# A state-space scan over pairs of time steps, and a last product by seven block products in place of eight

## The diff under test

The scan runs over pairs of time steps: two steps are stacked on the partitions, the recurrence has 256 steps, and the direct part (`direct`) gives what a step adds within its own pair. The rotation tables are made by VectorE beside the scan and no longer go to DRAM and back; inputs and outputs of the scan are rearranged by DMAs inside SBUF. The two small products are done in plain float32 and no longer in split parts. The subtractions for `w_lo` stand earlier among VectorE's instructions of that stage.

The last product takes each half of the columns as a 2 x 2 block product in Strassen's form with 7 products and 15 sums (Winograd's): four sums of the activations (`sums_of`), four of the weights (`turned`, five operations a contraction step, since one is made twice), and the rest on the results (`mix`, `take_first_half`, the ends of the halves, and additions by GpSimd). Weights come in quarters of 256 KB in a ring of 12, 112 in all, the first 8 blocks of a half with 3 quarters each and the next 8 with 4. The two parts of the summed activations are made between the first blocks (`SPLIT_AT`). The core of the diff, with removed lines left out:

```diff
...
+def block_at(n):
+    half, second, k = n // (2 * HALF_K), n // HALF_K % 2, n % HALF_K
+    return half, second, k
+def quarter_at(n):
+    half, second, k = block_at(n)
+    return half * 7 * HALF_K + (3 * HALF_K + 4 * k if second else 3 * k)
...
+        def ring(g):
+            return (LAST_UNIT + g // 4) % SLOTS, slice(g % 4 * 512, g % 4 * 512 + 512)
...
+            def load_quarter(g, k, col):
+                if g < RING:
+                    sp.wait_ge(tile_done, tiles_through(LAST_UNIT - SLOTS + g // 4))
+                else:
+                    sp.wait_ge(q_done, 2 * (g - RING + 1))
+                slot, part = ring(g)
+                sp.dma_start(w_raw[:, slot, part], w_out_v[:, k, col:col + 512]).then_inc(q_loaded[g % RING], 16)
...
+            def bu_of(T):
+                if T == 0:
+                    pe.wait_ge(b_w_done, 2)
+                elif T >= 2:
+                    pe.wait_ge(bu_used, T - 1)
+                pe.wait_ge(u_moved[T % 2], 64 * (T // 2 + 1))
+                into = [bank[:, :] for bank in (pair_bank, turn_bank)[T % 2]]
+                for r, b in ((0, 0), (0, 1), (1, 0), (1, 1)):
+                    rows = slice(64 * b, 64 * b + 64)
+                    last = nc.tensor.matmul(into[b][:, r * HALVES:(r + 1) * HALVES], b_w[rows, r, T, :], u_turn[rows, T % 2, :],
+                                            start=True, stop=True)
+                    last.then_inc(bu_done, 1)
+            def y_of(T):
+                pe.wait_ge(x_ready, T + 1)
+                if T == 0:
+                    pe.wait_ge(direct_ready, 2)
+                if T >= 2:
+                    pe.wait_ge(y_copied, T - 1)
+                blocks = [(b, par_, slice(64 * b + 32 * par_, 64 * b + 32 * par_ + 32)) for b in range(2) for par_ in range(2)]
+                for b, par_, here in blocks:
+                    nc.tensor.matmul(sum_bank[T % 2][here, 0:HALVES], direct[:, T, here], u_turn[:, T % 2, :], start=True, stop=False)
+                for r in range(2):
+                    for b, par_, here in blocks:
+                        last = nc.tensor.matmul(sum_bank[T % 2][here, 0:HALVES], (c_lam, c_w)[par_][:, r, 2 * T + b, :],
+                                                x_ri[:, r, b, par_:par_ + HALVES], start=False, stop=(r == 1))
                         if r == 1:
                             last.then_inc(y_done, 1)
...
             for n in range(PAIRS + QUADS):
                 name, i = ("merge0", n) if n < PAIRS else ("ssmgate", n - PAIRS)
...
+                if n % 2 == 1 and n // 2 < TILES:
+                    bu_of(n // 2)
+                if n % 2 == 1 and 1 <= n // 2 <= TILES:
+                    y_of(n // 2 - 1)
+                project(name, h_hi, h_lo, KD)(UNIT0[name] + i, i)
...
+            def block_product(bank, g, m_hi, m_lo, start, stop):
+                slot, part = ring(g)
+                nc.tensor.matmul(bank[:, :], m_hi, w_hi[:, slot, part], start=start, stop=False)
+                nc.tensor.matmul(bank[:, :], m_hi, w_lo[:, slot, part], start=False, stop=False)
+                return nc.tensor.matmul(bank[:, :], m_lo, w_hi[:, slot, part], start=False, stop=stop)
+            def first_pass(n, i, tb):
+                half, _, k = block_at(n)
+                hi, lo = sums12(k)
+                this, that = slice(tb * P, tb * P + P), slice((2 + tb) * P, (2 + tb) * P + P)
+                bank, m_hi, m_lo = ((a_banks, ya_r[:, k, that], ya_r[:, k, this]), (c_banks, hi[:, this], lo[:, this]),
+                                    (b_banks, hi[:, that], lo[:, that]))[i]
+                if half == 1 and k == 0:
+                    pe.wait_ge(bank_taken, (4, 6, 8)[i])
+                return block_product(bank[tb], quarter_at(n) + i, m_hi, m_lo, k == 0, k == HALF_K - 1)
+            def second_pass(n, i, tb):
+                half, _, k = block_at(n)
+                this, that = slice(tb * P, tb * P + P), slice((2 + tb) * P, (2 + tb) * P + P)
+                row = HALF_K + k
+                bank, m_hi, m_lo = ((d_banks, act_hi[:, row, that], ya_r[:, row, that]), (a_banks, act_hi[:, row, this], ya_r[:, row, this]),
+                                    (c_banks, act_lo[:, k, that], act_lo[:, row, that]), (b_banks, act_lo[:, k, this], act_lo[:, row, this]))[i]
+                if k == 0:
+                    if i == 0 and half == 1:
+                        pe.wait_ge(bank_taken, 2)
+                    if i >= 1:
+                        pe.wait_ge((p1_saved, u4_made, u2_made)[i - 1], 2 * half + 2)
+                return block_product(bank[tb], quarter_at(n) + i, m_hi, m_lo, k == 0, k == HALF_K - 1)
+            for n in range(BLOCKS - 2):
+                half, second, k = block_at(n)
+                if n == 0:
+                    pe.wait_ge(tile_free, TILE0["out"])
                 if half == 0:
...
+                    pe.wait_ge(m_low, SPLIT_ORDER.index((second, k)) + 1)
+                for i in range(4 if second else 3):
+                    pe.wait_ge(q_split, quarter_at(n) + i + 1)
+                    for tb in range(2):
+                        (second_pass if second else first_pass)(n, i, tb).then_inc(q_done, 1)
+            for tb in range(2):
+                for n in (BLOCKS - 2, BLOCKS - 1):
+                    pe.wait_ge(q_split, quarter_at(n) + 4)
+                    for i in LAST_ORDER:
+                        second_pass(n, i, tb).then_inc(q_done, 1)
...
+            def high_of_quarters(n):
+                second = block_at(n)[1]
+                for i in range(4 if second else 3):
+                    g = quarter_at(n) + i
+                    slot, part = ring(g)
+                    made = ((3, 0, 0, 1) if second else (0, 1, 2))[i]
+                    if made:
+                        act.wait_ge(t_made, turned_at(n) + made)
+                    else:
+                        act.wait_ge(q_loaded[g % RING], 16 * (g // RING + 1))
+                    nc.scalar.activation(w_hi[:, slot, part], w_raw[:, slot, part], ACT.Copy).then_inc(q_high, 1)
...
+                last = v.tensor_copy(b_w[:, r, 4:8, :].rearrange("p t n -> p (t n)"), (pair_bank, turn_bank)[r][1][:, :])
+            last.then_inc(b_w_done, 1)
+            link(v.memset(x_ri[:, :, :, 0:1], 0.0))
+            made = make_e(0)
+            low_through(UNIT0["merge0"] + 2)
+            for T in range(TILES):
+                n = 2 * T + 1
+                br, bi = (wide[1 + T % 2][:, :, r * HALVES:(r + 1) * HALVES] for r in range(2))
+                dve.wait_ge(v_step, made)
+                dve.wait_ge(bu_done, 4 * T + 4)
+                v.tensor_tensor(two(p0), br, two(er), ALU.mult)
+                v.tensor_tensor(two(p1), bi, two(ei), ALU.mult)
+                v.tensor_tensor(two(p2), bi, two(er), ALU.mult)
+                v.tensor_tensor(two(p3), br, two(ei), ALU.mult).then_inc(bu_used, 1)
+                merge_gate(n - 1)
+                dve.wait_ge(bu_used, T + 1)
                 v.tensor_tensor(zr, p0, p1, ALU.add)
                 a = mark(v.tensor_tensor(zi, p2, p3, ALU.subtract))
...
+                low_through(UNIT0["merge0"] + n + 1)
                 dve.wait_ge(v_step, a)
...
+                for z_ in (zr, zi):
+                    for b in range(2):
+                        mag2 = p_(AR)[:, 2 * T + b:2 * T + b + 1].to_broadcast([P, HALVES])
+                        part = z_[:, b * HALVES:(b + 1) * HALVES]
+                        last = v.tensor_tensor_scan(part, mag2, part, 0.0, ALU.mult, ALU.add)
+                    if z_ is zr:
+                        a = mark(last)
+                b = mark(last)
                 dve.wait_ge(v_step, a)
                 v.tensor_tensor(p1, zr, er, ALU.mult)
                 dve.wait_ge(v_step, b)
                 a = mark(v.tensor_tensor(p3, zi, ei, ALU.mult))
                 v.tensor_tensor(p0, zr, ei, ALU.mult)
                 b = mark(v.tensor_tensor(p2, zi, er, ALU.mult))
...
+                if T:
+                    dve.wait_ge(y_done, 4 * T)
                 dve.wait_ge(v_step, a)
...
+                v.tensor_tensor(x_ri[:, 0, :, 1:HALVES + 1], two(p1), two(p3), ALU.subtract)
                 dve.wait_ge(v_step, b)
...
+                v.tensor_tensor(x_ri[:, 1, :, 1:HALVES + 1], two(p0), two(p2), ALU.add).then_inc(x_ready, 1)
+                dve.wait_ge(x_ready, T + 1)
+                if T + 1 < TILES:
+                    made = make_e(T + 1)
+                low_through(UNIT0["merge0"] + n + 2)
+                merge_gate(n)
...
+            def sums_of(k):
+                a11, a21, a12, a22 = (ya[:, k + HALF_K * j, HALVES * i:HALVES * i + HALVES] for j in range(2) for i in range(2))
+                s1, s2, s3, s4 = (yb[:, k + HALF_K * j, HALVES * i:HALVES * i + HALVES] for j in range(2) for i in range(2))
+                v.tensor_tensor(s3, a11, a21, ALU.subtract)
+                link(v.tensor_tensor(s1, a21, a22, ALU.add))
```

(173 more changed lines are left out.)

600 lines of the change are left out of this document (297 added, 303 removed).

## The program it belongs to

```python
def s5_ssm(u, a_re, a_im, log_dt, b_re, b_im, c_re, c_im, d_skip):
    ...
    bu_re = jnp.einsum("blgc,gpc->blgp", ug, bb_re)
    bu_im = jnp.einsum("blgc,gpc->blgp", ug, bb_im)
    ...
    _, _, x_re, x_im = lax.associative_scan(s5_combine, (a_full_re, a_full_im, bu_re, bu_im), axis=1)
    y = (jnp.einsum("blgp,gcp->blgc", x_re, c_re.astype(jnp.float32))
         - jnp.einsum("blgp,gcp->blgc", x_im, c_im.astype(jnp.float32))
         + d_skip.astype(jnp.float32) * ug)
...
    gates = jax.nn.sigmoid(merge + b_merge).reshape(bsz, l, N_BRANCH, D_MODEL)
    mixed = gates[:, :, 0] * y_a + gates[:, :, 1] * y_b
    return x + mixed @ w_out
```

## The kernel as it stood

| what | value |
|---|---|
| median of three runs | 1188.05 us |
| the profiled execution, its time / its span | 1186.81 us / 1185.0 us |
| TensorE matmul busy | 1158.0 us (98%) |
| VectorE busy | 752.5 us (64%) |
| ScalarE busy | 403.4 us (34%) |
| GpSimd busy | 11.8 us (1%) |
| mean DMA rate | 114 GB/s |
| TensorE's granted clock, mean | 0.998 |

### Its profile

How to read it: one execution, slowest core, us unless ns; L and a number is a source line. 1 busy time by engine, 2 the same in 40 slices (tenths; PEclk the granted TensorE clock), 3 DMA queues, 4 the chain that set the end, 5 groups by cost and what they waited for, 6 DMA issues and landing times.

```text
span 1185.0 us, 13271 instructions
## 1 busy us (share of the span) xinstructions
PE 1158.0 (98%) x5357; PEld 949.8 (80%) x5357; DVE 752.5 (64%) x1317; ACT 403.4 (34%) x526; POOL 11.8 (1%) x12
## 2 busy tenths in 40 slices
PE   5999999999999999999999999999999999999997
PEld 4999888888777788887777777788888888887886
DVE  5887568999777778628999999443133343423324
ACT  7423243332376543332222323233222223313114
POOL 3000000000000000000000000000000000000000
PEclk9999999999999999999999999999999999999999
DMA  7444323223332237443433443332443343245223
GB/s 248 107 107 108 106 72 101 77 76 103 98 115 90 72 98 216 131 137 110 139 107 107 137 130 90 106 103 76 107 107 87 92 107 104 77 169 219 78 101 142
DMA packets 171885, 134.86 MB, mean 114 GB/s; under 512 B 10968, under 2 KB 158768, under 8 KB 170672
## 3 DMA queue, kind: packets, MB, share of 16 engines
q1 hardware_dynamic: 162912, 124.73, 36.1%
q10 hardware_dynamic: 8912, 9.29, 2.2%
HBM read 121.42 MB, written 12.58 MB: 113 GB/s over the span
## 4 chain that ended last, share of the span: by engine, by line
PE 83%; DVE 13%; DMA 1%; ACT 1%; issue 1%; SPq 0%; DVEq 0%; ACTq 0%
PE bank L405 21%; PE bank L407 20%; PE bank L406 20%; PE bank L655 5%; PE bank L657 5%; PE bank L656 5%; DVE w_lo L992 3%; DVE score L1097 2%; DVE small L1096 2%; PE bank L557 1%; PE bank L597 1%; PE bank L538 1%; DVE score L1085 1%; DMA xt<-in_x 1%; PE bank L547 1%
## 5 line engine op out<-in xcount | busy, mean ns | idle before, releaser
L405 PE MATMUL bank<-act_hi,w_hi 128*128 128x512 f32 (+1 forms) x1088 | 422.5, 388 | 2.6 <-DVE w_lo L992 2.6
L406 PE MATMUL bank<-act_lo,w_hi 128*128 128x512 f32 (+1 forms) x1088 | 416.9, 383 | 0.0
L407 PE MATMUL bank<-act_hi,w_lo 128*128 128x512 f32 (+1 forms) x1088 | 416.9, 383 | 0.0
L992 DVE TENSOR_TENSOR w_lo<-w_raw,w_hi 128x2048 fp32r<-128x2048 f32 x96 | 219.6, 2288 | 177.9 <-ACT w_hi L703 177.0
L703 ACT ACTIVATE w_hi<-w_raw 128x2048 fp32r<-128x2048 f32 (+1 forms) x97 | 184.8, 1905 | 184.1 <-DMA w_raw<-in_w_out 104.9
L405 PEld LDWEIGHTS bank<-act_hi,w_hi 128*128 128x128 f32 x1088 | 204.4, 188 | 48.5 <-issue 9.6
L407 PEld LDWEIGHTS bank<-act_hi,w_lo 128*128 128x128 f32 x1088 | 204.3, 188 | 38.5
L406 PEld LDWEIGHTS bank<-act_lo,w_hi 128*128 128x128 f32 x1088 | 204.5, 188 | 34.7
L655 PE MATMUL bank<-w_hi,act_hi 128*128 128x512 f32 x192 | 74.7, 389 | 0.0
L656 PE MATMUL bank<-w_lo,act_hi 128*128 128x512 f32 x192 | 74.7, 389 | 0.0
L657 PE MATMUL bank<-w_hi,act_lo 128*128 128x512 f32 x192 | 74.7, 389 | 0.0
(11 more groups left out here) (249 smaller groups left out, 1300.9 us busy)
## 6 DMA issues: line engine op xcount, KB each, us to landing
w_raw<-in_w_in SPq DMA_DIRECT2D x68, 1024.0 KB, 5.6
w_raw<-in_w_out SPq DMA_DIRECT2D x16, 1024.0 KB, 5.5
e_tables<-e_made ACTq DMA_DIRECT2D x16, 512.0 KB, 2.9
w_raw<-in_w_att_out SPq DMA_DIRECT2D x8, 1024.0 KB, 5.9
e_tab<-e_tables SPq DMA_DIRECT2D x16, 512.0 KB, 6.5
xt<-in_x SPq DMA_DIRECT2D x4, 1024.0 KB, 8.1
w_raw<-in_w_ssm_out SPq DMA_DIRECT2D x4, 1024.0 KB, 5.0
res<-in_x SPq DMA_DIRECT2D x4, 1024.0 KB, 11.7
```

Source lines behind the costliest of these rows:

```text
L405: nc.tensor.matmul(out_ap, wh, x_hi[k], start=(j == 0), stop=False)
L406: nc.tensor.matmul(out_ap, wh, x_lo[k], start=False, stop=False)
L407: last = nc.tensor.matmul(out_ap, wl, x_hi[k], start=False, stop=(j == n - 1))
L992: v.tensor_tensor(w_lo[:, u % SLOTS, :], w_raw[:, u % SLOTS, :], w_hi[:, u % SLOTS, :].bitcast(F32), ALU.subtract).then_inc(split_done, 1)
```

## Forecast, written ahead of the run

TensorE was taken to bound both changed stages, with VectorE setting the pace at the last product's start. Terms: -21.8 + 13 + 5 + 4 - 5.5 + 1 = -4.3 us, so 1184 us, range 1169 to 1199 us.

## Timing with the edit

The kernel now needs 1.5% more time.

The kernel takes 1205.70 us (1205.01 to 1207.05) where it took 1187.84 us: a ratio of 1.0151, interval 1.0134 to 1.0169. The forecast was 1184 us (1169 to 1199). The profiled execution of the change has a span of 1203.2 us, against 1185.0 us.

A forecast was written before the change was run, and what follows sets the result against it.

The forecast's parts named there:

- The 21.8 us on TensorE: Last product: seven products for eight take 768 matmuls to 672, 96 x 0.227 = 21.8 us less on TensorE.
- VectorE's price of an operation: Last product: a 512-wide VectorE operation costs 0.60 us among independent ones, 0.72 us when the next waits for it.
- VectorE's work up to the end of the first mixing: Start of last product: 24 quarter splits, about 16 weight sums, 11 activation splits, last gate and sums, about 48 us.
- The scan's gain: Small products in `merge0` 5.5 us less over eight in plain float32; setting up the scan adds about 1 us.
- The rival of the forecast: ScalarE-VectorE round trip slows every four-quarter block, about 1 us in each of 16: near 1200 us; slower by over 0.2%: 0.35.
- the second term: Last product: TensorE waits for VectorE again at the second `mix` and the change of halves, about 5 us.
- The first term: Last product, start to end of first `mix`: VectorE about 48 us, TensorE 34 us, so TensorE idles some 13 us.
- The end: After the last matmuls: more VectorE work before the store, growing by about 4 us.

## Review

### Why the prediction was wrong

**The main cause.** Strassen's form with seven block products relieves TensorE, which was busy throughout, and gives work to VectorE, which then sets the pace. TensorE does 96 matmuls fewer, 21.8 us, but each contraction step of a half needs seven quarters split and five weight sums on VectorE, whose busy time in the last product goes from 65 to 165 us. With the 80 weight sums left out, and with them ScalarE's waits for these sums, the kernel took 1176.6 us, 29.1 us less than the 1205.7 us of the change: that is more than the 25.9 us that the new product costs against the old one with the same scan (1179.8 us). How much of it is VectorE's time and how much the chain from the sum over ScalarE's high part to VectorE's low part is not shown, since both went together. In the change TensorE's stage has 31.9 us of holes (idle time between matmuls) and 6.0 us of slow clock, and what follows the last matmul is 8.3 us longer; less the 21.8 us, that is 24.4 of the 25.9 us. Even with the sums for nothing the new product is only 3.2 us faster than the old one.

**What held.** The 21.8 us on TensorE: 672 matmuls at 0.227 us are 152.5 us, and with the weight sums left out the stage came down to 161 us. VectorE's price of an operation: 0.60 us in a row, and 0.79 us linked where 0.72 us was forecast. VectorE's work up to the end of the first mixing, the sums of finished products that TensorE needs before it can go on: 48 us forecast, 47.7 us measured (from 995.76 to 1049.53 us, less 6.1 us in which it stood); in part that is luck, as the forecast counted 24 quarters and 16 sums where the trace has 26 and 18. The scan's gain held in direction: 4.5 us forecast, 8.1 us measured. Its two small products take 2.50 us for every two units of merge gates where they took 3.43 us, and the period of two units is 24.48 us where it was 25.69 us. The rival of the forecast was that the round trip between ScalarE and VectorE makes every block of four quarters slower than TensorE. It did not come about as such: a block takes VectorE 5.39 us, against 24 x 0.227 = 5.44 us on TensorE. But VectorE stands 0.70 us for ScalarE in each of the 16, and that is the reserve it lacks.

**What failed is the size of the waits in the last product.** The forecast put 13 us up to the end of the first mixing (by its own 48 us of VectorE and 34 us of TensorE rather 14 us) and 5 us behind it, for the second mixing and the change to the second half of the columns, and priced them as plain waits. The holes are 16.4 us up to there and 15.5 us behind it, and what the waits do to the clock adds 6.0 us. The larger miss is the second term: 3.5 us at the second mixing, 4.5 us at the change of halves, and 6.6 us in the last two blocks, for which the forecast had no term. The first term is nearly right where the order of the loads, named below, was changed: there the holes up to the first mixing are 12.4 us. The balance of 5.39 against 5.44 us leaves VectorE no way to catch up, so what delays it delays TensorE; three such delays were not seen beforehand:

- GpSimd's additions. The diff showed them and the forecast did not price them. While they run, VectorE's sums and splits take 1.5 us and more for 0.6 us; a block takes 10.8 us, once in each half. Left out, the kernel took 1200.4 us, 5.3 us less. The Trainium skill ("SBUF — State Buffer", section "SBUF: two separate sides") says that a VectorE operation with two SBUF inputs and a GpSimd operation that reads SBUF contend for a shared port pair. The trace agrees: operations with one input in PSUM ran at 0.6 us beside the same additions (two in 1.28 us at 1047.06 us), those with two in SBUF at 1.5 us.
- The order of the load queue. It stood 11.9 us for the last activation split before it issued the residual loads, with the next weights behind them, and VectorE stood 4.7 us for these. With the residual loads two blocks later the kernel took 1200.4 us, 5.35 us less.
- VectorE's multiplications by the final gain, put among its work for the last two blocks: without them the kernel took 1203.2 us, 2.5 us less.

With all three removed the kernel took 1190.9 us, so together they are 14.8 of the 25.9 us. But that is still 3 us over the kernel before and 11 us over the old product with the new scan: the new product loses without them too, as the holes that are left, 21.2 us, use up the 21.8 us that were saved. Some of these holes come from the order of the work: at each mixing TensorE waits for ScalarE's copy of a finished product, 5.4 and 2.4 us here, 4.3 and 2.4 us in the change. The copy stands behind the next block's high parts on ScalarE. No run moved it, and VectorE's first mixing, behind the same block's low parts, ended 2.4 us after the copy, so whether an earlier copy would gain is open.

**The slow clock** was no term of the forecast. After waits of 4.3 us and more the granted clock was 0.50, which is 1.2 of 2.4 GHz, and a 512-column matmul followed the last by 0.43 us. The Trainium skill ("TensorE: Matmul & The Clock Gate", section "Wait — 56ns, not 53.3ns?") has 426.7 ns from start to start for 512 columns at 1.2 GHz; the trace agrees. With the residual loads two blocks later, a wait of 2.3 us was also followed by a stretch at 0.50. The wait of 4.3 us that ended at 1047.28 us cost 2.3 us more in the eleven matmuls behind it.

**The end** was forecast at 4 us more and grew by 8.3 us, from 7.7 to 16.1 us. In the old form one token tile after another was finished by TensorE, and VectorE had 2.3 us of work left behind the last matmul; now the four tiles' last parts come within the last two blocks of products, and 8.5 us are left. It is as long without the weight sums (17.0 us) and without GpSimd's additions, late loads and multiplications (17.1 us), so VectorE's lateness doesn't make it. That the order of the last blocks does is argued from the chain of the end, which alternates between VectorE and ScalarE by token tile; no run changed that order alone.

### What to carry to other kernels

Work taken from the busiest engine is a gain only as far as the engine that receives the preparation has slack in that very stage: here it went from 37% to 86% busy, and the three disturbances of it that were taken out one by one had each cost time, 2.5 to 5.35 us. Add up the receiving engine's work block by block against the block of the engine that is relieved, and take a near tie as a loss, since nothing is left to absorb a mixing step, a late load or a second engine that slows it. Price a long wait of TensorE with the slow matmuls behind it, and look at how much finishing work the new order leaves for after the last matmul.

### What the runs showed of the hardware

- An addition of two 128x512 SBUF operands on GpSimd took 1.36 us beside VectorE operations with one input in PSUM (two in 2.72 us) and 1.71 us mostly beside VectorE operations with two in SBUF (six in 10.28 us), and made VectorE's like operation go from 0.60 to about 1.5 us (four in 6.09 us).
- Twelve float32 matmuls with 128 rows, 32 columns of weights and 256 columns of data, spread over four column blocks of the array, and four with 64 rows and 128 columns, took 2.50 us together, the return to the large matmuls included.
